# Best values, indices and positions of the key search in a PSUM bank, and the collected dots in another

**Profile.** How to read it: one execution, slowest core, us unless ns; L and a number is a source line. 1 busy time by engine, 2 the same in 40 slices (tenths; PEclk the granted TensorE clock), 3 DMA queues, 4 the chain that set the end, 5 groups by cost and what they waited for, 6 DMA issues and landing times.

```text
span 1917.1 us, 28311 instructions
## 1 busy us (share of the span) xinstructions
PE 1743.3 (91%) x8723; PEld 1537.1 (80%) x8723; DVE 1469.7 (77%) x2464; ACT 642.2 (33%) x879; POOL 923.5 (48%) x555
## 2 busy tenths in 40 slices
PE   1899999989979999998899699699699999999995
PEld 1787888767758899988899699699588888888884
DVE  4679999619446789999799498493388888888887
ACT  2323232342223333322344244243233333333332
POOL 2343445522223377776666567463244444444441
PEclk9799999989979999999999899899799999999997
DMA  8572322213213277776677978976899999999994
GB/s 316 221 273 77 110 88 95 81 46 111 76 44 110 88 248 244 246 252 227 216 254 253 374 253 279 338 252 265 273 343 350 357 352 353 355 351 358 356 354 150
DMA packets 312192, 449.94 MB, mean 235 GB/s; under 512 B 16936, under 2 KB 230184, under 8 KB 308045
## 3 DMA queue, kind: packets, MB, share of 16 engines
q1 hardware_dynamic: 270000, 285.79, 44.2%
q0 software_dynamic: 36864, 134.23, 20.8%
q10 hardware_dynamic: 5278, 29.30, 3.7%
HBM read 396.83 MB, written 52.43 MB: 234 GB/s over the span
## 4 chain that ended last, share of the span: by engine, by line
PE 43%; DVE 12%; DMA 5%; issue 2%; POOL 1%; ACT 0%; ACTq 0%; SPq 0%; DVEq 0%; POOLq 0%
PE ps L864 13%; PE ps L865 13%; PE ps L866 13%; PE ps L1036 4%; DMA tile_raw<-in_peer_uT 4%; DVE onehot L1419 1%; DVE gathered L1440 1%; DVE onehot L1425 1%; DVE pairs L1428 1%; DVE idx_u L1390 1%; DVE idx_u L1385 1%; DVE dots L1444 1%; DVE cand L1392 1%; DVE work L1386 1%; DVE pos_u L1408 0%
## 5 line engine op out<-in xcount | busy, mean ns | idle before, releaser
L773 ACT ACTIVATE tile_hi<-tile_raw 128x1024 fp32r<-128x1024 f32 x256 | 271.4, 1061 | 758.8 <-PE ps L866 705.8
L499 POOL TENSOR_TENSOR tile_lo<-tile_raw,tile_hi 128x1024 fp32r<-128x1024 f32 x128 | 311.4, 2434 | 226.0 <-ACT tile_hi L773 225.6
L471 POOL TENSOR_TENSOR w_lo<-w_raw,w_hi 128x2048 fp32r<-128x2048 f32 x44 | 205.6, 4673 | 394.6 <-ACT w_hi L608 394.6
L864 PE MATMUL ps<-hT_hi,tile_hi 128*128 128x384 f32 x1024 | 352.1, 344 | 33.2 <-POOL tile_lo L499 27.7
L506 POOL DMA_INDIRECT gathered<-in_peer_v,expert_v x128 | 224.1, 1751 | 290.8 <-DVE ps L1558 252.6
L866 PE MATMUL ps<-hT_hi,tile_lo 128*128 128x384 f32 x1024 | 345.6, 337 | 0.0
L865 PE MATMUL ps<-hT_lo,tile_hi 128*128 128x384 f32 x1024 | 345.5, 337 | 0.0
L864 PE MATMUL ps<-tile_hi,wt_hi 128*128 128x512 f32 x768 | 299.9, 390 | 12.4 <-DVE wt_lo L1539 12.4
L865 PE MATMUL ps<-tile_lo,wt_hi 128*128 128x512 f32 x768 | 299.6, 390 | 0.0
L866 PE MATMUL ps<-tile_hi,wt_lo 128*128 128x512 f32 x768 | 299.5, 390 | 0.0
L864 PEld LDWEIGHTS ps<-hT_hi,tile_hi 128*128 128x128 f32 x1024 | 195.1, 191 | 40.5 <-issue 22.3
(11 more groups left out here) (207 smaller groups left out, 2857.1 us busy)
## 6 DMA issues: line engine op xcount, KB each, us to landing
tile_raw<-in_peer_uT SPq DMA_DIRECT2D x128, 512.0 KB, 4.4
tile_raw<-in_peer_v SPq DMA_DIRECT2D x128, 512.0 KB, 7.1
w_raw<-in_w_in SPq DMA_DIRECT2D x28, 1024.0 KB, 5.2
acts_dram<-acts SPq DMA_DIRECT2D x128, 192.0 KB, 3.0
routes_dram<-stage ACTq DMA_DIRECT2D x24, 1024.0 KB, 11.8
acts_in<-acts_dram SPq DMA_DIRECT2D x128, 192.0 KB, 5.5
routes_in<-routes_dram SPq DMA_DIRECT2D x128, 192.0 KB, 6.7
ada_q<-in_w_ada SPq DMA_DIRECT2D x32, 512.0 KB, 7.5
```

The costliest lines, as they stand in the source:

```text
L471: pool.tensor_tensor(w_lo[:, u % SLOTS], w_raw[:, u % SLOTS], w_hi[:, u % SLOTS].bitcast(F32), ALU.subtract).then_inc(w_low, 1)
L499: pool.tensor_tensor(by_k(tile_lo[:, raw % 2]), tile_raw[raw], by_k(tile_hi[:, raw % 2].bitcast(F32)), ALU.subtract).then_inc(tile_low, 1)
L773: act.activation(by_k(tile_hi[:, raw % 2]), tile_raw[raw], ACT.Copy).then_inc(tile_high, 1)
L864: pe.matmul(dst, sh, mh, start=start, stop=False)
```

**Old kernel.**

- time, median of 3: 1918.81 us (1909.18 to 1918.86)
- time of the profiled execution: 1918.88 us
- its span: 1917.1 us
- TensorE (PE) busy: 1743.3 us, 91%
- VectorE (DVE) busy: 1469.7 us, 77%
- GpSimd (POOL) busy: 923.5 us, 48%
- ScalarE (ACT) busy: 642.2 us, 33%
- chain that ended last: PE 43%, DVE 12%, DMA 5% of the span

**Reference program.**

```python
def peer_ffn(h, w_q, subkeys1, subkeys2, expert_u, expert_v):
    ...
    def block_fn(hb):
        qv = (hb @ w_q).reshape(PEER_BLOCK, PEER_HEADS, PEER_DKEY)
        s1 = jnp.einsum('thd,nd->thn', qv[..., :half], subkeys1)
        s2 = jnp.einsum('thd,nd->thn', qv[..., half:], subkeys2)
        v1, i1 = lax.top_k(s1, PEER_TOPK)
        v2, i2 = lax.top_k(s2, PEER_TOPK)
        cand_s = (v1[..., :, None] + v2[..., None, :]).reshape(PEER_BLOCK, PEER_HEADS, -1)
        cand_i = (i1[..., :, None] * PEER_NKEYS + i2[..., None, :]).reshape(PEER_BLOCK, PEER_HEADS, -1)
        top_s, pos = lax.top_k(cand_s, PEER_TOPK)
        eidx = jnp.take_along_axis(cand_i, pos, axis=-1)
        wts = jax.nn.softmax(top_s.astype(jnp.float32), axis=-1).astype(hb.dtype)
        ug = expert_u[eidx]
        act = jax.nn.gelu(jnp.einsum('thkd,td->thk', ug, hb))
        vg = expert_v[eidx]
        return jnp.einsum('thk,thkd->td', wts * act, vg)
```

**Modification.** From the third head on, the best values of the second half, the indices as floats and the picked positions as floats lie in PSUM bank 0 instead of SBUF. The dots are collected in bank 3 in every stage, and ScalarE's Gelu reads them there and writes the SBUF tile. The first two heads keep the SBUF tiles (two of which get new names).

```diff
-        idx_f = place("idx_f", [P, 2, NB, TOPK])
+        idx_in_row = place("idx_in_row", [P, 2, NB, TOPK])
...
-        pick_f = place("pick_f", [P, 2, NB, TOPK])
+        pick_in_row = place("pick_in_row", [P, 2, NB, TOPK])
...
+        in_bank = [ps[:, 0, i * NC // 4:(i + 1) * NC // 4].rearrange("p (a b k) -> p a b k", a=2, b=NB) for i in range(3)]
+        dots_kept = ps[:, 3, 0:NPAIR]
...
-            act.activation(dots, dots, ACT.Gelu_apprx_tanh).then_inc(dots_gelu, 1)
+            act.activation(dots, dots_kept, ACT.Gelu_apprx_tanh).then_inc(dots_gelu, 1)
...
             def topk(h):
+
+                if h < 2:
+                    val_2, idx_f, pick_f = vals[:, 1], idx_in_row, pick_in_row
+                else:
+                    val_2, idx_f, pick_f = in_bank[0][:, 1], in_bank[1], in_bank[2]
+                best = (vals[:, 0], val_2)
...
-                each(lambda a, b: st.inc(dve.max(vals[:, a, b, 0:8], found_in(a, b))))
+                each(lambda a, b: st.inc(dve.max(best[a][:, b, 0:8], found_in(a, b))))
                 st.wait_apart()
-                each(lambda a, b: st.inc(dve.max_index(idx_u[:, a, b, 0:8], vals[:, a, b, 0:8], found_in(a, b))))
-                each(lambda a, b: st.inc(dve.match_replace(work[:, a, b], vals[:, a, b, 0:8], found_in(a, b), VERY_LOW)))
+                each(lambda a, b: st.inc(dve.max_index(idx_u[:, a, b, 0:8], best[a][:, b, 0:8], found_in(a, b))))
+                each(lambda a, b: st.inc(dve.match_replace(work[:, a, b], best[a][:, b, 0:8], found_in(a, b), VERY_LOW)))
                 st.wait_apart()
-                each(lambda a, b: st.inc(dve.max(vals[:, a, b, 8:16], work[:, a, b])))
+                each(lambda a, b: st.inc(dve.max(best[a][:, b, 8:16], work[:, a, b])))
                 st.wait_apart()
-                each(lambda a, b: st.inc(dve.max_index(idx_u[:, a, b, 8:16], vals[:, a, b, 8:16], work[:, a, b])))
+                each(lambda a, b: st.inc(dve.max_index(idx_u[:, a, b, 8:16], best[a][:, b, 8:16], work[:, a, b])))
 
                 st.inc(dve.tensor_tensor(cand.rearrange("p b (i j) -> p b i j", i=TOPK),
-                                         vals[:, 0].unsqueeze(3).broadcast_to(grid),
-                                         vals[:, 1].unsqueeze(2).broadcast_to(grid), ALU.add))
+                                         best[0].unsqueeze(3).broadcast_to(grid),
+                                         best[1].unsqueeze(2).broadcast_to(grid), ALU.add))
...
-                st.do(dve.tensor_copy(dots[:, bass.ds(r * NG, slots)], dots_now[:, 0:slots]))
+                st.do(dve.tensor_copy(dots_kept[:, bass.ds(r * NG, slots)], dots_now[:, 0:slots]))
```

**Forecast.** VectorE was taken to set the pace in the key search's last heads, with TensorE's idle time as what can return: about 13 us in the last three windows plus 1 or 2 before, about 14, giving 1905 us, between 1895 and 1917.

**Outcome.** The kernel now needs 1.3% less time.

The changed kernel takes 1893.44 us (median of 6, 1891.47 to 1895.7) against 1918.84 us (1909.18 to 1921.5) for the kernel before, run beside it: a ratio of 0.9872, 95% interval 0.9852 to 0.9892. The kernel before varies more from one execution to the next (1909 to 1921 us) than the changed one (1891 to 1896).

A forecast was written before the change was run, and what follows sets the result against it.

The forecast's parts named there:

- VectorE sets the pace, and TensorE waits behind it by way of GpSimd: Last heads of the key search: VectorE busy 41.22 of 42 us; TensorE waits for low parts GpSimd makes after the experts.
- The slow instructions are slow because the two engines disturb each other where both operands lie in SBUF: Key search: comparison, product, sum take 2321, 1650, 2195 ns beside GpSimd, against 1216 ns with one operand in PSUM.
- About 5 us less of VectorE per head: Key search: VectorE should need about 36 us a head instead of 41.5, after 6.4 saved and 1.2 added.
- the 41.5 and 36 given: VectorE's predicted need per head of the key search, in us: 41.5 before the change, about 36 after.
- the 60 ns each that was estimated: Short searches that write or read PSUM get slower: 20 instructions a head at 60 ns, 1.2 us.
- The other side: Key search: PSUM access costs roughly 30 short searches 200 ns or more each; about 1925 us; chance of slower 0.04.
- the 6.4 us saved: VectorE's saving per head on comparisons, products, sums and copies in the key search: 32 us over five heads.
- About 13 us of idle time come back in the last three windows: Last three windows of the key search: of TensorE's 14.9 us idle time, about 13 us should go.
- 1 or 2 us before that: Key search before 810 us: a further 1 or 2 us should be gained.
- The sum is the idle time that returns, 14 us: Whole gain: only TensorE's idle time can come back, since it must do its 64 tiles anyway; about 14 us.
- After the search the savings are off the path: After the key search: TensorE runs nearly without a gap, so savings on the copies are off its path.

**Why the prediction was right in direction and short in size.**

The main cause of the measured 25.4 us is that VectorE waits far less for GpSimd inside the key search, because the comparison, the product and the sum now have an operand in PSUM and the collected dots go to PSUM. It begins a head every 36.9 us instead of every 42.3, GpSimd gets each head's experts in time and is not kept from the low parts of the next tiles, and TensorE no longer starves: from 680 us to the transposes that close the search it idles 1.9 us instead of 19.3, and is busy 246.6 us instead of 255.2. With only the search's values, indices and positions in PSUM the kernel took 1898.2 us, and with only the dots there 1909.7, against 1915.2 for the kernel before beside them. That VectorE's time per head is what decides was shown by giving it back: with four extra comparisons of 1.2 us in each head, none of which waits for GpSimd, the changed kernel took 1916.6 us (ratio to the kernel before 0.9994 to 1.0016). About 0.9 of the 26.0 us that the trace shows, the lead at the start of the stage, lies ahead of the code that the change touches.

- **VectorE sets the pace, and TensorE waits behind it by way of GpSimd.** Right. GpSimd waited for heads' experts 19.2 us in sum between 640 and 956 us before, and TensorE 18.0 us for low parts; after, GpSimd shows no such wait there and TensorE 2.1 us.
- **The slow instructions are slow because the two engines disturb each other where both operands lie in SBUF.** Right. The disturbance is a full wait for the other engine's instruction. The sum over 128x1024 started at 861.88 us, GpSimd's subtraction ended at 863.31, and the sum ended at 864.40. With everything in SBUF but GpSimd filling its tiles with zeros instead of reading them, comparison, product and sum took 1227, 1226 and 1207 ns, against 2321, 1578 and 2354 from 683 to 928 us before. By the Trainium skill, "SBUF — State Buffer", section "Who interferes with whom", VectorE and GpSimd share one pair of SBUF ports, which one of them holds for a whole instruction. An instruction of VectorE with two inputs in SBUF contends with one of GpSimd that reads SBUF, not with one that only writes it. A copy can run in a mode that uses both pairs of ports, and in that mode it contends with GpSimd whatever GpSimd does. The traces agree with both: from 683 to 928 us, with the zeros, the means of the two-input instructions lay within 10 ns of those with an operand in PSUM (1217, 1218 and 1201), while a copy of three numbers that met a filling took 871 ns against 169 at best and ended with it.
- **About 5 us less of VectorE per head.** Right: 42.3 to 36.9 us is 5.4, though both ends lay 0.8 to 0.9 us above the 41.5 and 36 given. The comparison, the product, the sum and the copy fell to 1217, 1218, 1201 and 165 ns. Not foreseen was that waits move. The subtraction of 64 elements, with both inputs in SBUF, rose from 251 to 1378 ns, 6.8 us over six heads. The searches that now use PSUM cost almost nothing (283 ns with the result in PSUM, 278 in SBUF), far less than the 60 ns each that was estimated, which makes up for part of it.
- **The other side: access to PSUM costs about 30 short searches of a head 200 ns or more each, then about 1925 us.** It did not come: the cost was 5 ns. The sum was loose as well. The change touches 20 searches a head, and 30 at 200 ns are 6.0 us a head, which takes back the 6.4 us saved but doesn't make the kernel slower than before.
- **About 13 us of idle time come back in the last three windows.** Right: in the windows from 810 to 928 us 14.88 us fell to 0.88, so 14.0 came back.
- **1 or 2 us before that.** Somewhat small: from 680 to 810 us TensorE's idle time fell from 4.1 to 1.0 us.
- **The sum is the idle time that returns, 14 us.** This is the step that failed. What can come back was taken to be TensorE's idle time alone, and its busy time was put at nothing, as fixed by its 64 tiles. The idle time from 680 us to the transposes fell by 17.4 us, 3.4 more than the sum. The busy time fell by 8.6 us, a third of the gain: 1.0 us of it is the lead at the start of the stretch, and the other 7.6 us are what waits cost beyond their idle time. As an estimate from the timelines, 5.1 us are 35 matmuls behind long waits that started 0.32 us apart instead of 0.17, and 2.5 us are the slow start behind each of 16 waits instead of 7, about 0.28 us each. The profile before told of the first: its granted clock was 0.96, 0.92 and 0.99 in the three windows from 810 to 928 us, and 1.00 in all of them after. In the kernel before TensorE idled 4.75 us until 885.88 us. From 884 to 888 us its clock was 0.50, the lower of two levels, and from 888 to 892 us it was busy throughout at a mean of 0.74, with 19 matmuls where the next window, at 1.00, holds 25:

```profile
884.00:888.00 4.00, 2.12 (x7) 2.13 (x8) 3.87 (x5) 0.00 (x0) 3.82 (x3) 0.50 0.13 41
888.00:892.00 4.00, 4.00 (x19) 4.00 (x18) 3.96 (x6) 0.00 (x0) 3.37 (x4) 0.74 0.84 265
892.00:896.00 4.00, 4.00 (x25) 4.00 (x24) 3.80 (x20) 1.44 (x2) 2.44 (x2) 1.00 0.78 284
```

The Trainium skill, "Trainium Architecture — The Big Picture", section "The five engines, in one table", gives TensorE's effective clock as 1.2 GHz cold and 2.4 GHz once it has worked for a while. The trace agrees: 0.50 is the lower level and 1.00 the higher. The mean clock of 0.98 over 274.5 us gives much the same cost by another way: 0.04 of the stretch, some 11 us, at the lower level, worth about 5 us.

- **After the search the savings are off the path.** Right: 962.6 us before and 962.7 us after from the transposes to the end, although the 20 copies of the dots that lie in that stretch's loops fell from 332 to 165 ns.

**What to carry to other kernels.**

An instruction that takes far longer than others of its form and size is probably waiting, and the timeline of the other engine shows for what. Where VectorE is on the critical path beside a GpSimd that reads SBUF, one operand in PSUM frees an instruction with two inputs of that wait (here 2321 ns fell to 1217); but the waits that are taken away partly move to the next instruction that can wait, so judge by the period of the whole loop. When the gain is TensorE's starvation, count its busy time too: here the waits took 17.4 us of idle time and another 7.6 us of busy time, at the lower clock and in slow starts.

**What the runs showed of the hardware that was not expected.**

- The length of a VectorE instruction doesn't limit its wait: a copy of three numbers took up to 3072 ns and a subtraction of 64 elements up to 4271 ns in the kernel before, against 169 and 203 at best. The wait lasts as long as GpSimd's instruction: the 4271 ns ended at 614.83 us, 0.08 us after one of GpSimd's that took 4.59 us. It can also last over two in a row: the 3072 ns, from 845.15 us, ended at 848.22, when GpSimd had issued a fetch (until 845.79) and subtracted (until 848.19).
- A copy also waits for a GpSimd instruction that only fills its tile: one of three numbers took 871 ns and ended 0.02 us after the filling (0.95 us) beside it. Instructions with two inputs in SBUF took 1207 to 1227 ns on average beside the same fillings.
- A wait costs TensorE more than its idle time even where its clock stays at 1.00: about 0.28 us of busy time for each.
- VectorE holds GpSimd up as well: the subtraction of 2.40 us took 3.42 where a comparison had started 0.04 us ahead of it.
- Results of a search written to PSUM instead of SBUF cost 5 ns (283 against 278), and finding their indices with them read from PSUM cost nothing that can be seen (285 to 287 ns against 284 to 286). A conversion of 128x128 into PSUM took 284 to 294 ns against 219 to 227.
